# RWKV inverse: five dense tiles moved from between the levels to one stretch ahead of level 1

### What does this kernel compute?

```python
def step(s, inp):
    r_t, w_t, k_t, v_t, kk_t, b_t = inp
    s_kk = jnp.einsum('bhvk,bhk->bhv', s, -kk_t)
    s = s * w_t[:, :, None, :] + s_kk[..., None] * b_t[:, :, None, :] + v_t[..., None] * k_t[:, :, None, :]
    return s, jnp.einsum('bhvk,bhk->bhv', s, r_t)
```

```python
proj = u @ P['w_in'][l]
pa, pb, pc, pg = jnp.split(proj, [A_PROJ, A_PROJ + 2 * B_WIDTH, A_PROJ + 2 * B_WIDTH + 2 * C_KWIDTH + 2 * C_WIDTH], axis=-1)
```

### Which lines change?

The dense tiles in front of the first product of levels 2 (two tiles) and 3, 4 and 5 (one each) are taken out, and the stretch between the first block level and level 1 has eight tiles in place of three. The number of tiles and their order stay.

```diff
                 for c in range(NCH):
                     m = by_head(chunk(0, c), ao[0][:, c, :], istack)
                 m.then_inc(S["z_done"], 1)
-                dense_part(3)
+                dense_part(8)
                 pe.wait_ge(S["tok_ready"], n * 3 + 3)
                 for li in range(1, 6):
                     nch = NCH if li <= 2 else NCH - 1
                     nt = NCH if li < 2 else NCH - 1 if li < 5 else 0
-                    if li > 1:
-                        dense_part(2 if li == 2 else 1)
                     if li == 4 and more:
                         key_sums(l, p + 1)
                     pe.wait_ge(S["ao_ready"], n * 6 + (li + 1))
```

### Where does the old version spend its time?

The page is one execution under the profiler, slowest core; times in us unless marked ns, Lnnn a source line. Parts: engine busy times, 40 slices in busy tenths (PEclk is TensorE's granted clock), DMA queues, the critical chain, the costliest instruction groups (busy, mean ns, idle before and its releaser), DMA issues.

```text
span 1994.7 us, 36658 instructions
## 1 busy us (share of the span) xinstructions
PE 1961.8 (98%) x15320; PEld 1772.3 (89%) x15320; DVE 1204.5 (60%) x1945; ACT 769.0 (39%) x943; POOL 84.5 (4%) x164
## 2 busy tenths in 40 slices
PE   6999999999999999999999999999999999999998
PEld 6999988878677899999999999988886778999998
DVE  4776376656367576564377754855564666666643
ACT  4444363322332344333354444523324223443332
POOL 1111000000000000000011100000000000000000
PEclk9999999999999999999999999999999999999999
DMA  6887542433333443444458874334443334434442
GB/s 235 307 298 287 184 145 92 140 128 130 138 117 121 150 148 106 151 146 166 161 199 303 304 257 169 116 110 138 139 139 123 113 130 144 143 127 147 147 158 102
DMA packets 60844, 327.04 MB, mean 164 GB/s; under 512 B 7248, under 2 KB 7440, under 8 KB 34480
## 3 DMA queue, kind: packets, MB, share of 16 engines
q1 hardware_dynamic: 43200, 262.98, 38.1%
q0 software_dynamic: 17520, 62.27, 8.8%
HBM read 290.87 MB, written 34.36 MB: 163 GB/s over the span
## 4 chain that ended last, share of the span: by engine, by line
PE 95%; DVE 2%; ACT 1%; DMA 1%; DVEq 1%; issue 0%; SPq 0%; ACTq 0%
PE dps L710 46%; PE dps L614 11%; PE dps L564 11%; PE dps L649 10%; PE mx L764 8%; PE mx L948 2%; PE mx L666 1%; PE dps L637 1%; DMA raw<-in_wstream 1%; PE mx L980 1%; PE mx L564 1%; DVEq L1578 1%; PE mx L774 0%; PE mx L1037 0%; PE mx L965 0%; DVE x L1484 0%
## 5 line engine op out<-in xcount | busy, mean ns | idle before, releaser
L1083 ACT ACTIVATE whi<-raw 128x2048 fp32r<-128x2048 f32 (+1 forms) x147 | 269.7, 1835 | 486.4 <-PE dps L710 468.3
L710 PE MATMUL dps<-uh,whi 128*128 128x320 f32 x1408 | 430.2, 306 | 16.7 <-DVE wlo L1478 15.3
L1478 DVE TENSOR_TENSOR wlo<-raw,whi 128x2048 fp32r<-128x2048 f32 x136 | 311.7, 2292 | 212.1 <-ACT whi L1083 207.1
L710 PE MATMUL dps<-uh,wlo 128*128 128x320 f32 x1408 | 434.4, 309 | 0.0
L710 PE MATMUL dps<-ul,whi 128*128 128x320 f32 x1408 | 433.0, 307 | 0.0
L710 PEld LDWEIGHTS dps<-uh,whi 128*128 128x128 f32 x1408 | 264.8, 188 | 20.4 <-issue 15.4
L710 PEld LDWEIGHTS dps<-uh,wlo 128*128 128x128 f32 x1408 | 264.9, 188 | 0.0
L710 PEld LDWEIGHTS dps<-ul,whi 128*128 128x128 f32 x1408 | 264.0, 187 | 0.6
L614 PE MATMUL dps<-u,raw 128*128 128x320 f32 x768 | 234.8, 443 | 0.0
L710 PE MATMUL dps<-hfh,whi 128*128 128x320 f32 x704 | 220.4, 313 | 0.0
L710 PE MATMUL dps<-hfh,wlo 128*128 128x320 f32 x704 | 217.7, 309 | 0.0
(11 more groups left out here) (300 smaller groups left out, 3050.2 us busy)
## 6 DMA issues: line engine op xcount, KB each, us to landing
raw<-in_wstream SPq DMA_DIRECT2D x198, 1024.0 KB, 4.8
u<-in_wstream POOLq DMA_DIRECT2D x44, 512.0 KB, 7.4
split_store<-wha POOLq DMA_DIRECT2D x44, 512.0 KB, 8.0
raw<-in_wstream SPq DMA_DIRECT2D x44, 512.0 KB, 4.1
parts<-split_store SPq DMA_DIRECT2D x44, 512.0 KB, 5.2
hs<-in_st_hgrn POOLq DMA_DIRECT2D x8, 512.0 KB, 3.8
out_o_hgrn<-hs POOLq DMA_DIRECT2D x8, 512.0 KB, 2.9
out_yT<-x SPq DMA_DIRECT2D x2, 1280.0 KB, 4.5
```

The lines of the kernel that those rows point to most:

```text
L710: m = pe.matmul(dps[:, 2 * half + c, 0:T], w[:, k, c * P:(c + 1) * P], v[:, k0 + k, :], start=first and k == 0 and i == 0, stop=last and k ...
L1083: return nc.scalar.activation(out, in_, f, **kw)
L1478: return nc.vector.tensor_tensor(out, a, b, op)
```

### How fast was the old version?

| | before |
|---|---|
| median of 3 runs | 1997.2 us (1996.34 to 1997.49) |
| the profiled execution's own time | 1996.48 us |
| its span in the trace | 1994.7 us |
| PE (matmuls) busy | 1961.8 us, 98% |
| DVE (VectorE) busy | 1204.5 us, 60% |
| ACT (ScalarE) busy | 769.0 us, 39% |
| POOL (GpSimd) busy | 84.5 us, 4% |
| mean granted clock of TensorE | 0.999 of full speed |

### What happened to the run time?

Run time went up by 0.53%.

The changed kernel is slower. Its median is 2010.01 us (five executions: 2004.74, 2005.17, 2010.01, 2010.34, 2010.98), against 1997.2 us before (1996.34 to 1997.49); the ratio is 1.0053, with a 95% interval of 1.0042 to 1.0065. The five times lie in two groups some 5 us apart, and two causes will be needed for them. The profiled execution is of the upper group: its own time is 2010.98 us, its span 2009.2 us against 1994.7.

What follows compares the result with a forecast made beforehand. TensorE was taken to bound the kernel; losses of 0.7 us in each of six pairs (4.2 us) and 1.6 us in each of two last pairs (3.2 us) gave 7.4 us more, about 2004.6 us, range 2001.2 to 2008.

Steps and rivals of the forecast that it cites:

- the loss there at 1.0 us: Level 3 in pairs that prepare another: its first product waits for VectorE, so three tiles (1.3 us) give back only 0.3.
- a loss of 1.6 us: Last pair of each layer: levels follow VectorE's 3.5 us round, so of 2.2 us of tiles some 0.6 come back.
- the ninth tile's weights: Long stretch before level 1: the weights, now needed earlier, should land over a microsecond ahead.
- the saved change-over: Levels 2, 4 and 5: each stretch of tiles that goes saves about 0.2 us of switching; 0.1 us given back each.
- The other side, 1991 us: RWKV levels: VectorE slips ahead, corrections come in time, only saved switches remain, about 1991 us; chance of faster 0.03.

### Why was the prediction right in the way, and short in size?

**The main cause.** The profiled execution took 14.5 us longer, and 9.7 of them lie in the head pairs, because VectorE, which has other work within the levels, now brings the corrected inverse too late. In the six head pairs that prepare the next pair, TensorE stands idle 1.23 us ahead of level 3's first product; in the last pair of each layer, where VectorE does convolution taps, it waits 0.55 to 0.79 us ahead of levels 3, 4 and 5. With VectorE's 2.9 us preparation step moved ahead of level 1, and TensorE's program left as the change has it, the kernel took 1998.3 us, and a pair 22.53 us instead of 23.74. With the taps left out, the last pair took 21.56 instead of 23.21. With one tile put back ahead of level 3 and one fewer ahead of level 1, each pair took 0.44 or 0.45 us less: the tile is free where TensorE waits anyway. The tiles had not been a cost within the levels but the cover for VectorE's work, and the five of them cost their full 2.20 us where they went, in front of level 1, for which VectorE had done its part long before (it idled 3.23 us there).

**The way and the mechanism were right.** The prediction read from the trace before that VectorE could begin level 3's correction only 2.9 us after it took up the preparation, and put the loss there at 1.0 us; measured, levels 2 and 3 together give back 0.25 us for three tiles worth 1.32, a loss of 1.07. For the last pairs it foretold a loss of 1.6 us and 1.56 were measured, by the cause that it named, but the size is partly luck: with the round of 3.5 us that it took from the trace, and level 2's two tiles given back whole (0.88 us), the loss would have been 1.3. The three rounds took 3.62, 3.62 and 3.55 us, 0.27 more together than the same levels before. That the ninth tile's weights would be there in time held: the long stretch took 2.20 us more for five tiles of 0.44, with no wait in it.

**The term that was mis-sized is the saved change-over.** The prediction said that levels 2, 4 and 5, where VectorE is about ready, give back 0.1 us each beyond their tiles. Measured, they give back 0.03, 0.01 and -0.02 (0.91, 0.45 and 0.42 us for tiles worth 0.88, 0.44 and 0.44). Change-overs between small and dense products do go, but in their place the first product waits for the correction itself. From level 4 to level 5 of the changed kernel the last 16 small rows start 0.78 us ahead of the next level's first product, where 16 such rows in front of other small products take 0.51 or 0.52: 0.27 us of waiting, more than the 0.2 us that a change-over was put at. VectorE had been idle for 1.11 us when that correction came, so this wait is the way from TensorE to VectorE and back, and not VectorE's other work. No run changed this way by itself. At level 2 the 0.1 could not have counted in any case: level 3 follows VectorE, whose work hangs on level 1's products, and from these to level 3's first product it took 5.16 us where it took 5.40 before, 0.24 less in all for both levels. So a pair lost 1.09 us and not 0.7, 2.3 us over the six pairs, and the sum is 9.7 and not 7.4.

**The clock was not in the sum.** The forecast took the rest of the kernel as unchanged. In the profiled execution another 5.0 us lie in the last HGRN head of the two layers (3.35 and 1.67 us), where the granted clock falls to 0.50 behind eight products of 8 columns; in the second layer the kernel before had such a fall too, half as long. Three of five executions have the lower mean clock and lie near 2010 us, the others near 2005 us. With dense tiles set between those small products the trace had no fall there and five executions lay within 1.1 us of each other; but with the preparation step moved it fell also in a head that has such tiles, so what brings a fall stays open. The median, 2010.01, lies 2 us above the upper end of the range, and going by the profiled execution it is the clock that carries it there. That two executions lie within 0.6 us of the predicted 2004.6 is partly luck: 7.4 us were forecast for the pairs and 9.7 measured. An estimate from the traces closes the gap: 1994.7 us and 9.7, less the 1.7 us that the fall in the kernel before cost, are 2002.7, and the spans of the two were 2003.0 and 2003.4; but neither was profiled.

**The other side, 1991 us, had little behind it.** It took for granted that timely corrections would leave the whole saving of the change-overs, some 6 us. The run with VectorE made timely in the six pairs saved 0.12 us a pair against the kernel before, 0.7 us in all, and without the taps a last pair saved 0.09.

VectorE's prices can be told ahead. The Trainium skill, "VectorE: DVE Perf Modes", section on the TRN2 errata, gives (N+151)/0.96 ns for an fp32 tensor_tensor of N elements in a partition; an estimate by it for the preparation step is 1.16 us for each of its two instructions of 960 elements and 0.49 us for the one of 320. The trace agrees: 1.15, 1.16 and 0.49 us.

### What carries over to other kernels?

A filler on the busiest engine is not overhead to be tidied away: it covers what another engine does meanwhile. Before moving it, follow the other engine from its last release to the next one that the busy engine needs, in the level where it has the most to do; a filler that stands ahead of a wait is free, and one in front of work that is ready costs its full length. If fillers are to move, the other engine's long step must move with them, to where it idles. And look at the clock of stretches far behind the change: here it differed where no instruction had been changed.

### What did the runs show of the hardware?

TensorE's clock fell with TensorE never idle. In the first layer of the changed kernel it was granted 0.50 for some 6 us behind a stretch of small products that ended with eight of 8 columns in about 2 us, with the windows showing TensorE busy throughout; there three products of 320 columns (six rows) took 3.55 us instead of 1.86. The same instructions ran at full clock in the first layer of the kernel before. Every fall within a trace, before TensorE's last product, begins during or directly behind such a group of narrow products: the groups start at 1656.8 us in the kernel before, at 676.4 and 1669.7 in the changed one, and at 672.5, 1577.1 and 1662.1 with the preparation step moved. The group at 1577.1 had dense tiles between the narrow products. The Trainium skill, "TensorE: Matmul & The Clock Gate", Part 1, says that the activity check runs freely and does not start with the kernel; by that, the same instructions can be caught in one execution and not in another. That agrees with times in two groups for one kernel, and with the kernel with the preparation step moved, where four of ten executions took 2001.0 to 2002.4 us (mean clock 0.996 to 0.998) and the rest 1997.1 to 1998.6 (0.999 or 1.000). Why the changed kernel has the longer falls stays open: the shift of its last heads in time may be the reason, and no run here changed the shift alone. The core's mean clock is a weak sign by itself: in the later session the kernel before had executions at 0.997 with spans of 1995.1 us, so it matters where the clock falls, and only a trace tells that.
